# First block of a two-block transformer kernel: group norm and output projection in one stage, by pairs of chunks

## The chip, the cores and the metric

One core of a Trainium2 chip runs the whole kernel. The metric is the device time of one execution in microseconds (us), the median of several runs. Five engines work beside each other, each through its own list of instructions: TensorE (PE, with its weight loads as PEld), VectorE (DVE), ScalarE (ACT), GpSimd (POOL) and SyncE (SP), which here issues all the DMAs. They wait for each other on semaphores.

## The reference, cut to what matters

The first block works on 256 tokens of 1024 features. Three mixers give `y` (256 x 1024); `y` is normed in groups of 64 features, multiplied by a gain, and projected:

```python
y = jnp.concatenate([y_conv, y_sb, y_fox], axis=-1)
y = _rms(y.reshape(b, s, D_MIX // HEAD_DIM, HEAD_DIM)).reshape(b, s, D_MIX) * out_norm_g
x = x + gate1 * (y @ w_out)

h2 = rms_norm(x, norm2_g) * (1 + scale2) + shift2
return x + gate2 * moe_ffn(h2, router_w, router_b, w_mlp1, b_mlp1, w_mlp2, b_mlp2)
```

`_rms(y)` is `y / sqrt(mean(y*y) + 1e-6)`. Behind it come a mixture of 32 experts (`moe_ffn`) and a second block of two layers.

## The kernel before, in words

Features lie on the partitions: `self.h` holds `y` as 8 chunks of 128 features by 256 tokens, `self.res` the residual stream. The program is a row of stages (`stage()`, L240), each a block with one list of instructions per engine; a barrier stands between two stages, and no engine goes into the next before all have ended the one in hand. Within a stage the order of each engine is written out by hand, and counters on semaphores tie them.

The mixers end with a stage that turns `y` onto the partitions (`transposes`, L855: PE at L868, ACT at L882 and DVE at L892 copy from the banks of PSUM into `self.h`). Two stages follow.

**Group norm** (`group_norm`, L1550), four pairs of chunks, each 128 x 512. DVE squares all four pairs (L1560); PE multiplies each by a table that adds up halves of 64 partitions (L1580); DVE scales the sum and adds epsilon (L1565); ACT takes Ln (L1590) of all four pairs and then Exp(-0.5 x) (L1594); DVE multiplies each of the 8 chunks by its gain and its root (L1571, two a pair). PE also runs matmuls whose result nobody reads, two ahead of the sums and six behind them (`keep_warm`, L507, traced at L511).

**Output projection** (`out_project`, L1305, shared with the second block). Products are exact in parts: each weight and each input is split into a high part (rounded to fp32r) and the low rest, and three products (high x high, low x high, high x low) are added. `w_out` comes as four pieces of 1024 x 256 through a ring of four slots. ACT makes the high part of a piece (`split_high`, L528), DVE the low part (`split_low`, L537); in between, ACT makes the high part of the four pairs of inputs (`input_high`, L718) and DVE their low part (`input_low`, L724). The buffers of the split weights hold three pieces, so the fourth waits until the first is used up. PE runs output chunk g = 0 to 7 one after the other, over all 8 input chunks (L1324, 24 products each), after three unread matmuls. DVE adds each output chunk, times a gate, to `self.res` (L1358). SP issues two loads of expert weights (`moe_load`, L1635, 2 MB each) and then refills four slots of the ring (L421), each when the low part of its former piece is done.

Behind it stand `rms_modulate` (L659: squares, sum, root and scaling of `self.res`, four pieces of another weight on PE at L466, one more `moe_load`), the router (`route`, L1637) and the experts (`mixture`, L1870), whose weights stream through six slots of 2 MB: PE's use of a slot lets SP load the next (L1635, L1961).

Of the kernel before, what the change touches and what calls it, by code (L numbers as in the profile page):

```python
# [19 lines left out]
F32 = mybir.dt.float32  # L20
# [3 lines left out]
ALU = mybir.AluOpType  # L24
ACT = mybir.ActivationFunctionType
AX_X = mybir.AxisListType.X

P = 128
D = 1024
KC = D // P  # L30
S = 256
HD = 64
# [18 lines left out]
EPS_RMS = 1e-6  # L51
# [6 lines left out]
EARLY = [j for j in range(MOE_SLOTS) if not SHARED <= j < SHARED + RINGED]  # L58
# [162 lines left out]
class Builder:  # L221
# [34 lines left out]
    def allocate(self):  # L256
        nc = self.nc
# [59 lines left out]
        self.squares_added = self.counter("squares_added")  # L317
        self.centred = self.counter("centred")
        self.squared = self.counter("squared")
        self.norm_summed = self.counter("norm_summed")  # L320
        self.mean_ready = self.counter("mean_ready")
        self.variance_ready = self.counter("variance_ready")
# [1050 lines left out]
    def first_block(self):  # L1373
        nc = self.nc
        with ExitStack() as moe, ExitStack() as first:
            bufs = self.split_buffers("pr", 2, first, "right")
            self.opening("b_ada", "norm1_g", bufs)
            self.moe_landed = [self.counter(f"moe_landed{i}").sem for i in range(MOE_SLOTS)]
            self.moe_more = [self.sb("moe_ring", [P, 2 * KC, CW], ctx=moe)]
            self.mixers(bufs, first)  # L1380
            self.moe_more += [self.sb("moe_ring", [P, 2 * KC, CW], ctx=moe) for _ in range(2)]
            self.out_project(S, 1, False, ahead=lambda sp: [self.moe_load(sp, j, j % 2) for j in EARLY[1:3]])
            self.experts()

    def mixers(self, bufs, first):
        with ExitStack() as ctx:
# [23 lines left out]
            for h in range(HEADS):  # L1410
                heads.append(dict(q=[qk[0:HD, h, P * t:P * t + P] for t in range(2)], key=qk[0:HD, 6 + h, :],
                                  values=[tok_v(768, h, b) for b in range(2)], out=ytok[:, 0:2, HD * h:HD * h + HD]))
                for t in range(2):
# [4 lines left out]
            self.attention(heads, units, self.plan_rows([("b_ada", 1, 1, 4, KC), ("b_ada", 1, 2, 0, KC)], 6))  # L1418
            self.transposes([([ytok[:, t, P * (2 * i + c):P * (2 * i + c) + P] for c in range(2) for t in range(2)], P,
                              self.h[:, 2 + 2 * i:4 + 2 * i, 0:S]) for i in range(3)])  # L1420
            self.group_norm()

    def conv_and_gates(self, tok, conv, vpad, ctx):

# [122 lines left out]

        self.fox = fox

    def group_norm(self):  # L1550

        nc = self.nc
        with ExitStack() as ctx, self.stage() as block:
            sq = self.sb("gn_sq", [P, KC, S], ctx=ctx)

            @block.vector
            def _(dve):
                for c in range(4):
                    y = self.h[:, 2 * c:2 * c + 2, 0:S]
                    nc.vector.tensor_tensor(sq[:, 2 * c:2 * c + 2, :], y, y, ALU.mult)\  # L1560
                        .then_inc(self.dve_ready.sem, self.dve_ready.one())
                for c in range(4):

                    dve.wait_ge(self.pe_ready.sem, self.pe_ready.at(c + 1))
                    nc.vector.tensor_scalar(  # L1565
                        sq[:, 2 * c:2 * c + 2, :], self.bank[c][:, :].rearrange("p (c t) -> p c t", t=S),
                        1.0 / HD, EPS_RMS, ALU.mult, ALU.add).then_inc(self.dve_ready.sem, self.dve_ready.one())
                for c in range(4):
                    dve.wait_ge(self.act_ready.sem, self.act_ready.at(c + 1))
                    for k in (2 * c, 2 * c + 1):  # L1570
                        nc.vector.scalar_tensor_tensor(self.h[:, k, 0:S], self.h[:, k, 0:S],  # L1571
                                                       self.vec("out_norm_g")[:, k:k + 1], sq[:, k, :],
                                                       ALU.mult, ALU.mult)

            @block.tensor
            def _(pe):
                self.keep_warm(self.bank[4], 2, 512)
                for c in range(4):
                    pe.wait_ge(self.dve_ready.sem, self.dve_ready.at(c + 1))
                    nc.tensor.matmul(self.bank[c][:, :], self.tab("halves"),  # L1580
                                                       sq[:, 2 * c:2 * c + 2, :], start=True, stop=True)\
                                                           .then_inc(self.pe_ready.sem, self.pe_ready.one())
                self.keep_warm(self.bank[4], 6, 512)

            @block.scalar
            def _(act):
                for c in range(4):
                    v = sq[:, 2 * c:2 * c + 2, :]
                    act.wait_ge(self.dve_ready.sem, self.dve_ready.at(4 + c + 1))
                    nc.scalar.activation(v, v, ACT.Ln).then_inc(self.act_step.sem, self.act_step.one())  # L1590
                for c in range(4):
                    v = sq[:, 2 * c:2 * c + 2, :]
                    act.wait_ge(self.act_step.sem, self.act_step.count - 3 + c)
                    nc.scalar.activation(v, v, ACT.Exp, scale=-0.5)\  # L1594
                        .then_inc(self.act_ready.sem, self.act_ready.one())

    def experts(self):

# [1751 lines left out]
```

## Time and profile before

| what | value |
|---|---|
| median of 3 runs (lowest, highest) | 2418.26 us (2416.61, 2419.48) |
| the profiled execution's own time | 2415.14 us |
| its span, first to last instruction | 2413.3 us |
| PE busy | 2261.3 us (94%) |
| DVE, ACT, POOL busy | 936.5 us (39%), 637.1 us (26%), 111.8 us (5%) |
| mean granted clock of PE | 0.983 |

The profile is of one execution; its positions are us from the start of the span. A row of the timeline gives the start, the time from the start of the first to the end of the last instruction merged in it, the engine, the line, and the operation with its output and inputs; "x4" is four instructions in one row, and what stands in square brackets is the idle time in front of it and what ended it. An f32 matmul of this kernel leaves two records, an fp32r one leaves one. Records of PE overlap, so the step from one start to the next tells its rate.

### The profile page before, as it was taken

The page shows a single profiled execution, that of the slowest core. Times are in us where ns is not written, and L with a number is a line of the kernel's source. Part 1 is how long each engine was busy: PE and PEld are TensorE (multiplying, and loading weights), DVE is VectorE, ACT ScalarE, POOL GpSimd, SP SyncE. Part 2 cuts the span into 40 slices and gives each one's busy share as a digit, 9 for nine tenths or more (in the row PEclk, how much of TensorE's full clock was granted, in tenths as well). Part 3 has the DMA queues.
Part 4 walks back from the last instruction along what each step waited for, and adds up shares of the span by engine and source line. Part 5 has one row for each costly group of instructions (what it writes and reads, how often), then busy time and mean ns, then how long its engine had stood idle before and what let it go on. Part 6 is the DMA issues. An engine that isn't in the chain of part 4 may idle for free. (4 is left out here: it accounts for less than half of the span.)

```text
span 2413.3 us, 32516 instructions
## 1 busy us (share of the span) xinstructions
PE 2261.3 (94%) x13250; PEld 1442.3 (60%) x13250; DVE 936.5 (39%) x1709; ACT 637.1 (26%) x1020; POOL 111.8 (5%) x133
## 2 busy tenths in 40 slices
PE   7998999999999999999999988999999999889998
PEld 4856443433444444444478554668888878558997
DVE  3355321221111111111134556564344364566654
ACT  3333110100000000000052444342121253454333
POOL 0100000000000000000000024200000010111001
PEclk9999999999999999999999998999999999999999
DMA  9565899999999999999834434232332324445652
GB/s 337 147 255 208 331 404 428 428 429 428 427 429 429 428 429 428 428 429 428 360 119 144 140 123 158 70 88 83 100 105 83 101 78 162 140 148 143 182 175 88
DMA packets 198629, 605.91 MB, mean 251 GB/s; under 512 B 8672, under 2 KB 153056, under 8 KB 164736
## 3 DMA queue, kind: packets, MB, share of 16 engines
q1 hardware_dynamic: 198528, 604.48, 65.4%
q8 instruction: 74, 1.21, 0.2%
q14 instruction: 27, 0.22, 0.0%
HBM read 603.40 MB, written 1.05 MB: 250 GB/s over the span
## 5 line engine op out<-in xcount | busy, mean ns | idle before, releaser
L1961 PE MATMUL banks<-moe_ring,moe_x 128*64 128x512 f32 (+1 forms) x1920 | 351.1, 609 | 43.1 <-DMA moe_ring<-in_w_mlp 43.1
L1961 PEld LDWEIGHTS banks<-moe_ring,moe_x 128*64 128x64 f32 (+1 forms) x1920 | 117.2, 129 | 265.7 <-issue 264.9
L2173 DVE SCALAR_TENSOR_TENSOR res<-banks,mod,res 128x256 f32<-128x256 f32 x136 | 59.5, 479 | 519.7 <-PE banks L1982 501.8
L2527 PE MATMUL banks<-ff_xhi,ff_whi 128*128 128x512 f32 (+1 forms) x704 | 237.7, 338 | 7.9 <-DVE ff_xlo L2423 7.2
L2527 PE MATMUL banks<-ff_xhi,ff_wlo 128*128 128x512 f32 (+1 forms) x704 | 236.6, 336 | 0.0
L2527 PE MATMUL banks<-ff_xlo,ff_whi 128*128 128x512 f32 (+1 forms) x704 | 236.6, 336 | 0.0
L537 DVE TENSOR_TENSOR ff_wlo<-ring,ff_whi 128x2048 fp32r<-128x2048 f32 (+2 forms) x72 | 152.1, 2112 | 97.2 <-ACT ff_whi L528 94.7
L2066 ACT COPY moe_x<-banks 128x256 f32<-128x256 f32 x68 | 25.4, 373 | 597.3 <-PE banks L1921 597.3
L528 ACT CAST ff_whi<-ring 128x2048 fp32r<-128x2048 f32 (+2 forms) x72 | 126.8, 1761 | 124.8 <-PE banks L2559 118.3
L2527 PEld LDWEIGHTS banks<-ff_xhi,ff_whi 128*128 128x128 f32 x704 | 133.6, 190 | 25.2 <-DVE ff_xlo L2423 7.9
L2527 PEld LDWEIGHTS banks<-ff_xlo,ff_whi 128*128 128x128 f32 x704 | 133.6, 190 | 13.7
L2527 PEld LDWEIGHTS banks<-ff_xhi,ff_wlo 128*128 128x128 f32 x704 | 133.6, 190 | 13.6
L759 PE MATMUL banks<-pr_whi,pr_xhi 128*128 128x512 f32 (+3 forms) x336 | 125.8, 374 | 4.9 <-DVE pr_xlo L2423 4.9
L759 PE MATMUL banks<-pr_whi,pr_xlo 128*128 128x512 f32 (+3 forms) x336 | 125.1, 372 | 0.0
L759 PE MATMUL banks<-pr_wlo,pr_xhi 128*128 128x512 f32 (+3 forms) x336 | 125.1, 372 | 0.0
L537 DVE TENSOR_TENSOR pr_wlo<-ring,pr_whi 128x2048 fp32r<-128x2048 f32 (+1 forms) x34 | 75.8, 2229 | 123.4 <-ACT pr_whi L528 123.4
L2559 PE MATMUL banks<-ff_hid_hi,ff_whi 128*128 128x512 f32 (+1 forms) x352 | 119.2, 339 | 0.4 <-DVE ff_wlo L537 0.3
L2559 PE MATMUL banks<-ff_hid_lo,ff_whi 128*128 128x512 f32 (+1 forms) x352 | 118.3, 336 | 0.0
L2559 PE MATMUL banks<-ff_hid_hi,ff_wlo 128*128 128x512 f32 (+1 forms) x352 | 118.3, 336 | 0.0
L1961 PE MATMUL banks<-ring,moe_x 128*64 128x512 f32 (+1 forms) x640 | 113.3, 594 | 3.2 <-DMA ring<-in_w_mlp 3.2
L1973 PE MATMUL banks<-moe_ring,moe_hid 128*64 128x512 f32 (+1 forms) x640 | 113.3, 595 | 0.0
L1973 PE MATMUL banks<-ring,moe_hid 128*64 128x512 f32 (+1 forms) x640 | 113.3, 595 | 0.0
(444 smaller groups left out, 3448.5 us busy)
## 6 DMA issues: line engine op xcount, KB each, us to landing
moe_ring<-in_w_mlp SPq DMA_DIRECT2D x128, 2048.0 KB, 17.1
ring<-in_w_mlp SPq DMA_DIRECT2D x64, 2048.0 KB, 15.7
ring<-in_w_ada SPq DMA_DIRECT2D x64, 1024.0 KB, 5.0
ring<-in_w_ffn_in SPq DMA_DIRECT2D x88, 512.0 KB, 5.1
ring<-in_w_in SPq DMA_DIRECT2D x60, 512.0 KB, 4.9
ring<-in_w_out SPq DMA_DIRECT2D x24, 512.0 KB, 4.3
ring<-in_w_ffn_out SPq DMA_DIRECT2D x32, 384.0 KB, 3.2
front<-in_w_ada SPq DMA_DIRECT2D x8, 1024.0 KB, 16.4
```

Source lines behind the costliest of these rows:

```text
L528: self.nc.scalar.copy(self.piece(bufs[0], x % depth, kn, width), src)\
L537: self.nc.vector.tensor_tensor(self.piece(bufs[1], x % depth, kn, width), src, self.piece(bufs[0], x % depth, kn, width).bitcast(F32), ALU ...
L759: mm = nc.tensor.matmul(target(g, out), a, b, start=(k == 0 and term == 0), stop=(k == KC - 1 and term == 2))
L1961: mm = nc.tensor.matmul(u_bank[o][c:c + n_cols, :], x[:, 2 * kk + r, c:c + n_cols], self.moe_piece(2 * kk + m)[:, at:at + 512], start=Fals ...
L1973: mm = nc.tensor.matmul(y_bank[o][c:c + n_cols, :], hid[:, 4 * half + r, c:c + n_cols], self.moe_piece(KC + 2 * half + m)[:, at:at + 512], ...
L2066: nc.scalar.copy(dst, misc(half)[:, 0:PAIR * k].rearrange("p (k c) -> p k c", k=k))\
L2173: return nc.vector.scalar_tensor_tensor(r, source, self.mod[:, 5, d, 0:1], r, ALU.mult, ALU.add)
L2527: mm = nc.tensor.matmul(bank[:, 0:width], w[:, k, :], xp[:, k, :], start=(k == 0 and term == 0), stop=(k == KC - 1 and term == 2))
L2559: mm = nc.tensor.matmul(self.bank[d][:, 0:width], w[:, k - k0, :], hp[:, k, :], start=(k == 0 and term == 0), stop=(k == fp - 1 and term = ...
```

## The change

`group_norm` goes, and a new `norm_out_project` does norm and projection of the first block in one stage (the second block keeps `out_project`). What it issues:

- POOL: a memset of a 128 x 1 epsilon, then the squares of pairs 2 and 3. DVE: the squares of pairs 0 and 1.
- ACT makes the high part of the first weight piece at the start of the stage, DVE the low part after its squares.
- ACT takes Ln straight from PSUM, with scale 1/64 and epsilon as bias; DVE's step in between is gone. Ln, Exp and the inputs' high parts are interleaved by pairs.
- DVE: gain and root of pairs 0 to 2, low part of pair 0, gain and root of pair 3, low parts of pairs 1 to 3, then low parts of weight pieces 1 and 2.
- PE: one unread matmul, the four sums, four unread matmuls; then output chunks 0 and 1 together, pair by pair of inputs; then output chunks 2 to 7 as before.
- ACT makes the high parts of weight pieces 1 to 3 after all inputs. SP's two expert loads and four refills start with the new stage.

```diff
-            self.out_project(S, 1, False, ahead=lambda sp: [self.moe_load(sp, j, j % 2) for j in EARLY[1:3]])
+            self.norm_out_project(lambda sp: [self.moe_load(sp, j, j % 2) for j in EARLY[1:3]])
...
-            self.group_norm()
...
+    def norm_out_project(self, ahead):
...
+            def square(eng, c):
+                eng.tensor_tensor(pair(sq, c), pair(self.h, c), pair(self.h, c), ALU.mult)\
+                    .then_inc(self.squares[c].sem, self.squares[c].one())
+
+            @block.gpsimd
+            def _(pool):
+                nc.gpsimd.memset(eps[:, :], EPS_RMS).then_inc(self.pool_ready.sem, self.pool_ready.one())
+                for c in (2, 3):
+                    square(nc.gpsimd, c)
+
+            @block.tensor
+            def _(pe):
+                def products(g, c):
+                    i, c0 = g // 2, P * (g % 2)
+                    hi, lo = (b[:, i % 3, :, c0:c0 + P] for b in bufs)
+                    for k in (2 * c, 2 * c + 1):
+                        for term, (wp, xp) in enumerate(((hi, xhi), (lo, xhi), (hi, xlo))):
+                            mm = nc.tensor.matmul(self.bank[g][:, 0:S], wp[:, k, :], xp[:, k, :],
+                                                  start=(k == 0 and term == 0), stop=(k == KC - 1 and term == 2))
+                    return mm
+
+                self.keep_warm(self.bank[3], 1, 512)
+                for c in range(4):
+                    pe.wait_ge(self.squares[c].sem, self.squares[c].at(1))
+                    nc.tensor.matmul(self.bank[4 + c][:, :], self.tab("halves"), pair(sq, c), start=True, stop=True)\
+                        .then_inc(self.pe_ready.sem, self.pe_ready.one())
+                self.keep_warm(self.bank[3], 4, 512)
+                pe.wait_ge(self.lo_ready.sem, self.lo_ready.at(1))
+                for c in range(4):
+                    pe.wait_ge(self.xlo_ready.sem, self.xlo_ready.at(c + 1))
+                    for g in range(2):
+                        mm = products(g, c)
+                        if c == 3:
+                            mm.then_inc(self.sums_ready.sem, self.sums_ready.one())
+                for g in range(2, KC):
+                    pe.wait_ge(self.lo_ready.sem, self.lo_ready.at(g // 2 + 1))
+                    for c in range(4):
+                        mm = products(g, c)
+                    mm.then_inc(self.sums_ready.sem, self.sums_ready.one())
+
+            @block.scalar
+            def _(act):
+                def log(c):
+                    act.wait_ge(self.pe_ready.sem, self.pe_ready.at(c + 1))
+                    nc.scalar.activation(pair(sq, c), self.bank[4 + c][:, :].rearrange("p (c t) -> p c t", t=S), ACT.Ln,
+                                         bias=eps[:, 0:1], scale=1.0 / HD).then_inc(self.act_step.sem, self.act_step.one())
...
+                def high(c):
+                    act.wait_ge(self.dve_ready.sem, self.dve_ready.at(c + 1))
+                    nc.scalar.copy(pair(xhi, c), pair(self.h, c)).then_inc(self.xhi_ready.sem, self.xhi_ready.one())
+
+                self.split_high(act, bufs, n, 0)
+                act.wait_ge(self.pool_ready.sem, self.pool_ready.at(1))
+                log(0)
+                log(1)
+                root(0)
+                log(2)
+                root(1)
+                log(3)
+                root(2)
+                high(0)
+                root(3)
+                for c in range(1, 4):
+                    high(c)
+                for i in range(1, 4):
+                    self.split_high(act, bufs, n, i)
+
+            @block.vector
+            def _(dve):
...
+                for c in range(2):
+                    square(nc.vector, c)
+                self.split_low(dve, bufs, n, 0, 1)
+                for c in range(3):
+                    norm(c)
+                low(0)
+                norm(3)
+                for c in range(1, 4):
+                    low(c)
+                for i in range(1, 3):
+                    self.split_low(dve, bufs, n, i, i + 1)
+                for g in range(KC):
+                    dve.wait_ge(self.sums_ready.sem, self.sums_ready.at(g + 1))
+                    r = self.res[:, g, 0:S]
+                    nc.vector.scalar_tensor_tensor(r, self.bank[g][:, 0:S], self.mod[:, 2, g, 0:1], r, ALU.mult, ALU.add)\
+                        .then_inc(self.res_ready.sem, self.res_ready.one())
+                    if g == 1:
+                        self.split_low(dve, bufs, n, 3, 4)
+
+            @block.sync
+            def _(sp):
+                ahead(sp)
+                self.refill(sp, 4)
```

`root(c)` is Exp(-0.5 x) of the pair on ACT; `norm(c)` the two multiplications by gain and root on DVE, after `root(c)`; `low(c)` the low part of the input pair, after `high(c)`.

## Rows read from the trace of the kernel before

**Rows 1.** Page, part 5: experts' first products (busy, mean ns | idle before, releaser).

```profile
L1961 PE MATMUL banks<-moe_ring,moe_x 128*64 128x512 f32 (+1 forms) x1920 | 351.1, 609 | 43.1 <-DMA moe_ring<-in_w_mlp 43.1
```

**Rows 2.** Stretches: length, busy of PE, PEld, DVE, ACT, POOL, clock, DMA, GB/s.

```profile
214.10:237.50 23.40, 23.27 (x192) 23.07 (x192) 11.57 (x14) 4.53 (x3) 0.00 (x0) 1.00 0.71 301
262.00:269.70 7.70, 7.70 (x50) 5.86 (x49) 4.24 (x27) 1.49 (x4) 0.00 (x0) 1.00 0.60 240
```

**Rows 3.** Timeline of PE: norm, then the first and the last product.

```profile
198.21 1.96 PE L511 MATMUL banks<-tables 128*128 128x512 f32 x4 [0.98 <-PEq L242]
200.00 3.60 PE L1580 MATMUL banks<-gn_sq,tables 128*128 128x512 f32 x8
203.43 5.31 PE L511 MATMUL banks<-tables 128*128 128x512 f32 x12
...
214.11 0.36 PE L1324 MATMUL banks<-op_xhi,op_whi 128*128 128x256 f32 x1 [2.13 <-DVE op_xlo L724]
...
237.10 0.28 PE L1324 MATMUL banks<-op_xlo,op_whi 128*128 128x256 f32 x1
```

**Rows 4.** Timeline of DVE over both stages.

```profile
198.21 2.50 DVE L1560 TENSOR_TENSOR gn_sq<-h 128x512 f32<-128x512 f32 x4 [0.69 <-PEq L242]
201.06 0.69 DVE L1565 TENSOR_SCALAR gn_sq<-banks 128x512 f32<-128x512 f32 x1 [0.35 <-PE banks L1580]
...
205.54 3.26 DVE L1571 SCALAR_TENSOR_TENSOR h<-h,vecs,gn_sq 128x256 f32<-128x256 f32 x8 [1.22 <-ACT gn_sq L1594]
211.07 2.29 DVE L537 TENSOR_TENSOR op_wlo<-ring,op_whi 128x2048 fp32r<-128x2048 f32 x1 [2.27 <-ACT op_whi L528]
213.28 2.49 DVE L724 TENSOR_TENSOR op_xlo<-h,op_xhi 128x512 fp32r<-128x512 f32 x4
...
237.42 0.48 DVE L1358 SCALAR_TENSOR_TENSOR res<-banks,mod,res 128x256 f32<-128x256 f32 x1 [2.39 <-PE banks L1324]
```

**Rows 5.** Timeline of ACT over both stages.

```profile
201.78 0.63 ACT L1590 ACTIVATE gn_sq<-gn_sq 128x512 f32<-128x512 f32 x1 [3.94 <-DVE gn_sq L1565]
...
204.90 2.17 ACT L1594 ACTIVATE gn_sq<-gn_sq 128x512 f32<-128x512 f32 x4
209.14 1.90 ACT L528 CAST op_whi<-ring 128x2048 fp32r<-128x2048 f32 x1 [2.07 <-PEq L242]
210.94 2.17 ACT L718 CAST op_xhi<-h 128x512 fp32r<-128x512 f32 x4
```

**Rows 6.** Timeline of SP's DMA issues.

```profile
209.12 0.82 SPq L1635 DMA_DIRECT2D moe_ring<-in_w_mlp  x2
213.39 11.40 SPq L421 DMA_DIRECT2D ring<-in_w_ada  x4
238.25 0.33 SPq L1635 DMA_DIRECT2D moe_ring<-in_w_mlp  x1
...
276.95 0.80 SPq L1635 DMA_DIRECT2D moe_ring<-in_w_mlp  x2
```

**Rows 7.** Timeline of POOL alone, in the convolution's stage.

```profile
109.05 0.10 POOL L1442 MEMSET b_vpad<- 128x4 f32 x1 [107.78 <-POOLq L242]
109.23 1.28 POOL L1444 TENSOR_TENSOR b_vpad<-b_conv 128x512 f32<-128x512 f32 x1
```

**Rows 8.** Timeline of POOL and DVE side by side, second block.

```profile
1406.83 1.12 POOL L2953 TENSOR_TENSOR b_tok<-gl_near,gl_cum 128x512 f32<-128x512 f32 x1 [12.76 <-POOLq L242]
1406.84 1.65 DVE L2953 TENSOR_TENSOR b_tok<-gl_near,gl_cum 128x512 f32<-128x512 f32 x1 [5.72 <-PEq L242]
...
1407.90 1.61 POOL L2953 TENSOR_TENSOR b_tok<-gl_near,gl_cum 128x512 f32<-128x512 f32 x1
1408.42 1.64 DVE L2953 TENSOR_TENSOR b_tok<-gl_near,gl_cum 128x512 f32<-128x512 f32 x1
```

**Rows 9.** Timeline of ACT: a copy out of PSUM.

```profile
196.39 0.59 ACT L882 COPY h<-banks 128x512 f32<-128x512 f32 x1 [4.15 <-PE banks L868]
```

**Rows 10.** Convolution's stage: PE's first products (timeline), then a stretch, columns as rows 2.

```profile
109.09 1.03 PE L1473 MATMUL banks<-vecs,h 128*128 128x6 f32 x8 [0.77 <-PEq L242]
...
112.00:114.00 2.00, 2.00 (x5) 0.97 (x5) 1.79 (x3) 0.25 (x2) 2.00 (x3) 0.50 0.00 0
```

More of the change, by code:

```diff
@@ L319, in allocate @@
         self.squared = self.counter("squared")
+        self.squares = [self.counter(f"squares{c}") for c in range(4)]
         self.norm_summed = self.counter("norm_summed")
@@ L1548, in conv_and_gates, with root @@
         self.fox = fox
-    def group_norm(self):
+    def norm_out_project(self, ahead):
         nc = self.nc
+        n = self.plan_use([2] * 4)
         with ExitStack() as ctx, self.stage() as block:
+            bufs = self.split_buffers("op", 3, ctx)
+            xhi, xlo = self.split_input("op", ctx, S)
             sq = self.sb("gn_sq", [P, KC, S], ctx=ctx)
+            eps = self.sb("gn_eps", [P, 1], ctx=ctx)
+            pair = lambda buf, c: buf[:, 2 * c:2 * c + 2, 0:S]
+            def square(eng, c):
[40 more added lines that the diff above has]
+                                         bias=eps[:, 0:1], scale=1.0 / HD).then_inc(self.act_step.sem, self.act_step.one())
+                def root(c):
+                    act.wait_ge(self.act_step.sem, self.act_step.at(c + 1))
+                    nc.scalar.activation(pair(sq, c), pair(sq, c), ACT.Exp, scale=-0.5)\
+                        .then_inc(self.act_ready.sem, self.act_ready.one())
+                def high(c):
[16 more added lines that the diff above has]
+                    self.split_high(act, bufs, n, i)
@@ L1556, in _ @@
             @block.vector
             def _(dve):
[L1558 to L1567, printed above, removed]
@@ L1568, in _, with norm @@
-                for c in range(4):
+                def norm(c):
                     dve.wait_ge(self.act_ready.sem, self.act_ready.at(c + 1))
                     for k in (2 * c, 2 * c + 1):
[L1571 to L1595, printed above, removed]
+                        op = nc.vector.scalar_tensor_tensor(self.h[:, k, 0:S], self.h[:, k, 0:S],
+                                                            self.vec("out_norm_g")[:, k:k + 1], sq[:, k, :],
+                                                            ALU.mult, ALU.mult)
@@ new lines, in norm, with low @@
+                    op.then_inc(self.dve_ready.sem, self.dve_ready.one())
+                def low(c):
+                    dve.wait_ge(self.xhi_ready.sem, self.xhi_ready.at(c + 1))
+                    nc.vector.tensor_tensor(pair(xlo, c), pair(self.h, c), pair(xhi, c).bitcast(F32), ALU.subtract)\
+                        .then_inc(self.xlo_ready.sem, self.xlo_ready.one())
+                for c in range(2):
+                    square(nc.vector, c)
+                self.split_low(dve, bufs, n, 0, 1)
```

## The prediction

> **What bounds the kernel now.** I read the page first: PE is busy 94% of the span, and its largest wait is 43.1 us for expert weights [rows 1]. Those waits come later than the change; what is to be shown is that time saved ahead of the experts is not lost in them. Then the timeline of each engine from the barrier at 198.2 us to the end of the projection. PE looks busy there, but all of it up to the first product is four sums and unread matmuls: the barrier opens at 198.21, the first product starts at 214.11, waiting for the low part of the first input pair, and the last starts at 237.10 [rows 3]. From 214.11 on PE is the limit: 192 products in 23.1 us at full clock [rows 2, 3], 0.12 us each. So the two stages are 15.9 us of preparation and 23 us of products, and only the preparation can shrink.
>
> The preparation is a relay. DVE squares four pairs (0.69 us alone, a step of 0.60 in a row), scales each sum for 0.69, waits for Ln and Exp of all pairs, multiplies eight chunks in 3.26 [rows 4]. Then a barrier; ACT's high part of the weight, 1.90; the low part on DVE, 2.29 from 211.07; the inputs' low parts from 213.28; the product 0.83 after that [rows 3 to 5].
>
> **The change, part by part.** All positions below use 198.21 as start; of a row of several instructions I use the mean step.
>
> *PE ahead.* One unread matmul instead of two. An f32 matmul takes 0.86 (3.43 for four sums, 200.00 to 203.43 [rows 3]); the first began 0.07 late, so PE is free at 199.14, and pair 0, squared by 198.9, is summed then. Its result is usable 1.06 after its start (200.00 to DVE at 201.06 [rows 3, 4]).
>
> *Squares on two engines.* POOL needs about 0.18 for the memset and 1.28 for a square of this size alone [rows 7], with DVE squaring at the same time. The same pair of operations, two inputs from SBUF on both engines, stands side by side in the second block, and they take turns [rows 8]. POOL ran 1.12, DVE's first took 1.65 instead of 0.69, POOL's second 1.61, DVE's second 1.64. A waiting POOL operation ended 1.02 after DVE's (1408.49 to 1409.51), a waiting DVE one 0.55 after POOL's (1409.51 to 1410.06). So: pair 0 on DVE ends 198.89; pair 2 on POOL, blocked until then, 199.91; pair 1 on DVE 200.46; pair 3 on POOL 201.48. The low part of weight piece 0 asks at 200.5, behind POOL's pair 3, and pays its 2.29 less 0.14 from there: 203.63. Bounds for the whole collision: nothing (then DVE is through at 202.4, ACT's 1.90 from 198.2 plus 2.29), and the other order, in the second rival.
>
> A rule speaks against this part. The Trainium skill, GPSIMD Engine Reference, Engine selection, sends elementwise multiplication of a tile to VectorE, as GpSimd is about twice as slow. With all four squares on DVE (2.50, until 200.71 [rows 4]) the low part would end at 203.0 and the same steps as below give a first product near 206.2, 7.9 us earlier than before. So by the rule the split of the squares costs some 0.8 us.
>
> *Sums and roots.* PE follows the squares in order: pair 1 at 200.5, pair 2 at 201.36, pair 3 at 202.22; results at 201.56, 202.42 and 203.28. Four unread matmuls (3.44) keep PE until 206.5. DVE's scaling, four times 0.69 on the path of each pair, is gone: ACT reads PSUM with scale and bias. No row has Ln from PSUM; nearest are Ln from SBUF at 0.63 [rows 5] and a copy out of PSUM at 0.59 [rows 9]. I take 0.63; at 0.59 or at 0.70 the end of the relay does not move, since DVE is later. Bias and scale I cost at nothing for the same reason. ACT then runs Ln 0 from 200.2, Ln 1 from 201.6, Exp 0 until 202.8, Ln 2, Exp 1 until 203.8, Ln 3 until 204.4, Exp 2 until 204.9 (0.52 to 0.61 each [rows 5]), the high part of pair 0 until 205.5, Exp 3 until 206.0.
>
> *DVE to the first product.* From 203.63: pairs 0 and 1 times gain and root, four at 0.41 [rows 4], until 205.3; pair 2 (root there since 204.9) until 206.1; the low part of pair 0 from 206.12; the product 0.83 after its start, as now: **206.95**. PE is free from its unread matmuls 0.45 us before. DVE is last, ACT a little earlier, PE's filler next.
>
> *Products behind.* Output chunks 0 and 1 together take 12 products a pair of inputs, 1.44 us. DVE gives the low parts of pairs 1 to 3 at about 208.3, 208.9 and 209.5, each in time. Chunk 2 needs weight piece 1: ACT, after the last high part (208.2), 1.90, until 210.1, DVE 2.25, until 212.35, while PE is through with 48 products at 212.7. That is covered by 0.35 us only; if DVE or ACT slip more, PE waits by the excess. Piece 2 follows at 214.6 (needed at 218.5). Piece 3 waits for the end of chunks 0 and 1, as now, ends near 217.8 and is needed at 224.2. DVE's first two residual additions sit between, at 0.48 each, off the path.
>
> *Moved DMAs.* The expert loads go out at 198.2 instead of 209.12, the four ring refills at about 203.6, 212.4, 214.6 and 217.8 instead of from 213.39 on [rows 6]. They cost nothing: DMA is only 71% busy between 214 and 237.5 [rows 2], all must land before the next stage, and they get earlier against its start. SP waits in that list, and nothing else is behind it.
>
> *Removed.* One barrier, unread matmuls, four scalings: inside the 15.9.
>
> **The sum.** 214.11 - 206.95 = 7.16; I take 7.1. The products then run 23 us as now and the residual ends 0.8 behind the start of the last [rows 3, 4]. The saving passes on whole: each later step starts from a barrier. The experts' DMA queue does not hold it, as DMA is 60% busy from 262 to 269.7 [rows 2] with slots full, and its stream starts again when PE gives a slot free at 276.95 [rows 6]. Against the profiled execution's own 2415.14 us that is 2408.0; the median of the runs shown is 2418.26, 3.1 above it, so **2411.2** on the median. A measurement of this kernel can tell some 0.2%, 4.84 us, from no change.
>
> **Rivals.**
> - *No collision.* If squares of a tile with itself don't block each other, DVE ends the weight at 202.4, Exp 2 ends at 204.4, and the product starts at 206.05: 8.05 saved, 2410.2. For it: the input of a square is one tile, not two as there. Against: that collision as the trace has it [rows 8]. 0.12.
> - *The weight goes first.* If DVE's low part (2.29) gets in ahead of POOL's pair 3, that square ends at 203.8, its sum starts then, the filler keeps PE until 208.2: 5.9 saved, 2412.4. Against: the one that waited longer went next [rows 8]. 0.10.
> - *It doesn't reach the end*, or products do not advance with the norm: a wait of the experts or for piece 1 eats most of it. For it: 43.1 us of waits for weights [rows 1]. Against: see the sum. 0 to 4 saved, 2414.3 to 2418.3. 0.10.
> - *Slower: the clock.* PE has less filler (5 unread matmuls for 11), and pauses near 200 and 206.6. In the convolution's stage, full of 6-column products, the granted clock fell to 0.50, the lower of its two levels, 1.2 GHz [rows 10], though PE counted as busy. At that rate a product takes 0.24, so each us of the low level costs 0.5: 14 us of it eat the saving, 24 us, the whole projection, make it slower by 0.2%. All 192 at 0.24 is 23 more, less 7: 2434. Against: new pauses are shorter than today's 0.98 and 2.13, with clock 1.00 behind them [rows 2, 3]. 0.03; one short dip within the forecast would cost 1 to 2 us.
>
> **How the numbers follow.** The forecast, with the turns as they stand: 0.65. Forecast and first two rivals (0.87) all save over 4.84, by 1 to 3 us; the runs before scatter by 1.7 below and 1.2 above their median, which puts about 0.06 of that under the bound. Faster 0.81, same 0.15, slower 0.04. Range: 2410.2 less 1.7 is 2408.5 below; above, 2412.4 plus 1.2 and a short dip, 2415.2. What is left out is most of the last two rivals.
>
> **What would show it.** DVE's second square and the low part of weight piece 0 stretched to about 1.6 and 3.1 us, POOL's squares to about 1.5 each; the first product about 8.75 us after the stage opens (15.9 now), released by the low part of pair 0; no gap of PE before output chunk 2; 192 products at 0.12. Wrong if the first product is released by PE's filler, if PE stops before chunk 2, or if the experts' wait for weights grows by what was saved.

## The result and the profile after

The changed kernel takes 2404.67 us (median of 5 runs, 2403.92 to 2406.01), the kernel before 2418.26 us (5 runs, 2414.53 to 2426.95). The ratio is 0.9942 [0.9924, 0.996]: faster, by 13.6 us where 7.1 were forecast, and below the range (2408.5). Both kernels were run again beside the experiments. The changed one gave 0.9958 [0.9938, 0.9977] in 12 runs (median 2410.29) and 0.9963 [0.9948, 0.9978] in 5 (median 2403.73). The forecast's ratio, 2411.2 / 2418.26 = 0.9971, is outside the first interval and inside the two later ones. Over all runs, the 129 of the kernel before (shared by the experiments, copies among them) have a mean of 2418.4 us and the 22 of the changed one 2407.6 us: **10.8 us, give or take 1.1** (one standard error, here and below). By these means about 3 of the 13.6 us were the luck of five runs, and 3.7 more than was forecast, give or take 1.1, remain to be explained.

The profiled execution of the changed kernel has a time of its own of 2404.13 us and a span of 2402.3 us, 11.0 less than the one before. The lines that answer to [rows 3 to 6] are these; a row's first two numbers are its start and its length in us. PE, from the opening of the joined stage on:

```profile
195.58 1.10 PE L512 MATMUL banks<-tables 128*128 128x512 f32 x2 [0.98 <-PEq L242]
196.51 1.02 PE L1585 MATMUL banks<-gn_sq,tables 128*128 128x512 f32 x2
197.77 2.84 PE L1585 MATMUL banks<-gn_sq,tables 128*128 128x512 f32 x6 [0.24 <-DVE gn_sq L1562]
200.45 3.60 PE L512 MATMUL banks<-tables 128*128 128x512 f32 x8
203.99 0.36 PE L1578 MATMUL banks<-op_xhi,op_whi 128*128 128x256 f32 x1
```

DVE, from its squares to the first line of the next stage:

```profile
195.58 2.14 DVE L1562 TENSOR_TENSOR gn_sq<-h 128x512 f32<-128x512 f32 x2 [0.69 <-PEq L242]
197.64 3.12 DVE L538 TENSOR_TENSOR op_wlo<-ring,op_whi 128x2048 fp32r<-128x2048 f32 x1
200.68 2.56 DVE L1638 SCALAR_TENSOR_TENSOR h<-h,vecs,gn_sq 128x256 f32<-128x256 f32 x6
203.16 0.68 DVE L1645 TENSOR_TENSOR op_xlo<-h,op_xhi 128x512 fp32r<-128x512 f32 x1
...
227.30 0.48 DVE L1662 SCALAR_TENSOR_TENSOR res<-banks,mod,res 128x256 f32<-128x256 f32 x1 [2.39 <-PE banks L1578]
228.53 2.77 DVE L675 TENSOR_TENSOR h<-res 128x256 f32<-128x256 f32 x8 [0.75 <-PEq L242]
```

ACT and POOL at the opening, and SP's issues:

```profile
195.55 1.90 ACT L529 CAST op_whi<-ring 128x2048 fp32r<-128x2048 f32 x1 [0.33 <-PEq L242]
197.64 0.69 ACT L1605 ACTIVATE gn_sq<-banks,gn_eps 128x512 f32<-128x512 f32 x1 [0.19 <-PE banks L1585]
```

```profile
195.54 0.10 POOL L1567 MEMSET gn_eps<- 128x1 f32 x1 [63.79 <-POOLq L242]
195.59 3.02 POOL L1562 TENSOR_TENSOR gn_sq<-h 128x512 f32<-128x512 f32 x2
```

```profile
195.53 0.82 SPq L1710 DMA_DIRECT2D moe_ring<-in_w_mlp  x2
200.79 14.18 SPq L422 DMA_DIRECT2D ring<-in_w_ada  x4
```

Read from the opening: the first product comes 203.99 - 195.58 = 8.41 us after it (15.90 in [rows 3]). POOL's squares end at 3.03, the low part of weight piece 0 at 5.18, the low part of input pair 0 starts at 7.58, and the product starts 0.83 behind that, as before (214.11 - 213.28 [rows 3, 4]), with no idle time of PE ahead of it. The expert loads leave at the opening.

Two profiles are too few to say where 11 us went, so the table uses three of each kernel. A stage runs from one named instruction to the next: the opening is DVE's first square, "next stage" is DVE's first row of L675 (L674 before), the experts run from their first product to the start of the last matmul that puts their results back.

| us | before: the profile shown, copy 1, copy 2 | changed: the profile shown, copy 1, copy 2 | difference of the means |
|---|---|---|---|
| opening to first product | 15.90, 18.01, 18.20 | 8.41, 9.97, 8.42 | -8.4 |
| first product to next stage | 24.18, 25.64, 25.67 | 24.54, 24.53, 24.53 | -0.6 |
| next stage to experts | 31.47, 30.86, 31.34 | 30.56, 30.31, 30.22 | -0.9 |
| experts | 942.32, 942.37, 942.31 | 940.57, 940.61, 940.59 | -1.7 |
| ahead of the opening | 198.2, 202.7, 195.9 | 195.6, 204.0, 196.3 | -0.3 |
| behind the experts | 1201.3, 1203.8, 1205.4 | 1202.6, 1203.5, 1201.1 | -1.1 |

The first four rows add up to 11.6 us less, near the 10.8 of the runs. What stands ahead of the opening varies by 7 and 8 us within a kernel, what stands behind the experts by 4 and 2, more than the kernels differ there; that the part ahead was 2.6 us shorter in the first profile after than in the one before lies within that scatter.

### The profile page after: what moved, and what is told of

The parts are those of the page before. It is cut to its first block and busy times, and to the rows that moved or that the text cites. A ratio compares the mean times of both kernels' runs of the same rounds, so it can differ in the third digit from the quotient of the medians.

```text
span 2402.3 us, 32476 instructions
## 1 busy us (share of the span) xinstructions
PE 2259.5 (94%) x13238; PEld 1442.2 (60%) x13238; DVE 936.7 (39%) x1703; ACT 637.2 (27%) x1020; POOL 117.0 (5%) x136
```

## The experiments

Four theories stand in the expectations. **S**: the gain is in the joined stage alone, and what exceeds it is scatter of the runs. **F**: the loads issued earlier also shorten the router and the experts. **E**: the kernel before runs a stretch of its last experts at the lower clock, the changed one doesn't. **W**: PE's pauses ahead of the products of the kernel before bring the lower clock to the products themselves. Of the kernels below, none leaves out a part of the output; the unread matmuls that are added or taken away give nothing that is used.

### Both kernels again (c_before, c_after, c_before2, c_after2)

No edit.

> The kernel before once more, unchanged, timed against itself. Theory S (the stage gives 7.4 us, the other 6 us of the 13.6 are scatter, above all of where PE's clock is granted at its lower level): the runs spread over 5 us or more and their median lies between 2411 and 2420; the profile shows the norm opening at another place than 198.2 us by 1 to 3 us, with other stretches at the lower clock. Theory F (the change also shortens what lies behind its stage by 3 to 6 us): the median is within 2 us of 2418 and the scatter is small beside 6 us.

> The changed kernel once more, unchanged. Theory S: a ratio to before nearer to 0.997 (7.4 us) than to 0.9942, median 2406 to 2411; the stage from opening to first product is 8.4 to 8.5 us again, the part ahead of the stage differs from 195.6 us. Theory F: again 12 to 14 us faster, median 2403 to 2406.

> The kernel before again, for more runs and a third profile. Open is whether the 2 us by which the changed kernel gains more than its stage are real. Theory S (the stage alone, 7.1 us, the rest by chance of where the lower clock falls): experts 940.6 or 942.4 us as chance has it, router 30.2 to 31.5. Theory E (the kernel before always has a stretch at the lower clock in the experts' last pair): 942.3 again.

> The changed kernel again. Theory S: pooled over all runs the means come to 7 to 9 us apart; experts 940.6 or 942.4. Theory E: 9.5 to 11 us apart, experts 940.6 again.

The copies of the kernel before gave 1.0001 [0.9985, 1.0016] (12 runs, median 2419.42) and 1.0016 [1.0001, 1.003] (9 runs, 2419.62); those of the changed one are given above. Their profiles are in the table, and two things stand out. First, in copy 1 and copy 2 of the kernel before the opening to the first product takes 2.1 and 2.3 us longer than in the profile that the prediction rests on, and the products take 1.5 longer. The stretches say why. Columns: window, its length, busy time (and instructions) of PE, PEld, DVE, ACT, POOL, granted clock, DMA share, GB/s. First the profile shown, some 4 us ahead of the first product and the 6 us from there:

```profile
210.11:214.06 3.95, 1.87 (x5) 0.56 (x3) 2.99 (x3) 3.95 (x6) 0.00 (x0) 1.00 0.97 328
214.11:220.11 6.00, 6.00 (x50) 6.00 (x51) 6.00 (x6) 2.61 (x2) 0.00 (x0) 1.00 1.01 429
```

Copy 1 of the kernel before, the same two stretches, and ahead of them the 8 us from the opening:

```profile
202.69:210.69 8.00, 8.00 (x14) 3.52 (x15) 5.04 (x8) 1.87 (x3) 0.00 (x0) 0.73 0.01 3
216.70:220.65 3.95, 1.86 (x5) 0.56 (x3) 3.00 (x3) 3.95 (x6) 0.00 (x0) 0.99 0.97 336
220.70:226.70 6.00, 6.00 (x38) 6.00 (x39) 6.00 (x6) 2.60 (x2) 0.00 (x0) 0.73 1.02 433
```

Copy 2 of the kernel before, the two stretches:

```profile
210.06:214.01 3.95, 1.88 (x5) 0.57 (x3) 2.99 (x3) 3.95 (x6) 0.00 (x0) 1.00 1.00 336
214.06:220.06 6.00, 6.00 (x38) 6.00 (x38) 6.00 (x6) 2.61 (x2) 0.00 (x0) 0.72 1.02 433
```

The changed kernel's first profile:

```profile
199.99:203.94 3.95, 3.95 (x10) 1.52 (x8) 3.93 (x9) 3.95 (x9) 0.00 (x0) 1.00 1.04 442
203.99:209.99 6.00, 6.00 (x51) 6.00 (x51) 5.31 (x7) 4.64 (x4) 0.00 (x0) 1.00 0.91 389
```

Ahead of the products, PE in the kernel before is busy for 1.87 of 3.95 us: three unread matmuls, and then 2.13 idle [rows 3]. In two of its three profiles the 6 us behind that idle time ran at a mean clock of 0.72 or 0.73, part of them at 1.2 GHz, with 38 products where full clock gives 50. In the changed kernel PE is busy for all 3.95 us, and the products ran at 1.00 in all three profiles. The norm's own dip (0.73 in copy 1) is found in both kernels: copy 1 of the changed one needed 9.97 us to the first product, with 4.2 us of it at the lower clock, where the two others needed 8.41 and 8.42.

Second, the experts take 942.3 us or 940.6, each within 0.06 in three profiles, and S has no place for that.

The router's 0.9 us can be read from the same profiles. In it PE waits once, for the last slice of another weight. The kernel before, and the changed one:

```profile
258.11 1.06 PE L466 MATMUL banks<-ring,cond_pair 128*32 128x512 f32 x8 [1.58 <-DMA ring<-in_w_ada]
```

```profile
247.44 1.06 PE L467 MATMUL banks<-ring,cond_pair 128*32 128x512 f32 x8 [0.67 <-DMA ring<-in_w_ada]
```

That wait is 1.58, 0.94 and 1.45 us in the three profiles of the kernel before and 0.67, 0.42 and 0.32 in those of the changed one. Less the wait, the way from the next stage to the experts is 29.9 us in every one of the 14 profiles of this document, so the wait is the whole difference.

### No unread matmuls ahead of the products (k_filler), more of them in the kernel before (b_warm)

In the changed kernel, behind the four sums:

```diff
-                self.keep_warm(self.bank[3], 4, 512)
```

In the kernel before, ahead of the products of the first block:

```diff
-                self.keep_warm(self.bank[7], 3, 512)
+                self.keep_warm(self.bank[7], 5 if ahead else 3, 512)
```

> The changed kernel without the four unread matmuls between the sums and the first product, so that PE stands idle from 4.9 to 8.4 us after the stage opens. If DVE's low part of the first pair is what starts the products, the first product stays at 8.4 us; if the unread matmuls held it, it comes earlier. If they are needed for the clock, the products or the stage behind run some time at the lower clock and the 24.5 us from first product to the next stage grow by 1 to 7; otherwise 24.5 and no difference in the total.

> The kernel before with five instead of three unread matmuls ahead of its first product in the first block, so that PE pauses 0.6 us there and not 2.1. Theory W (that pause draws the lower clock at the first products, in two of three profiles of the kernel before and in all three changed kernels that paused there, at a cost of 1.5 us): first product at 15.9 us after the norm opens where the clock is high, the first 6 us of products at clock 1.00, 24.2 us from first product to the next stage, and a mean over the runs 1 to 2 us under that of the kernel before. Theory S (chance): the lower clock again at the first products in some two of three, the same mean within 1 us.

`k_filler` gave 0.9974 [0.9957, 0.9991] (12 runs, median 2410.55); its mean is 6.5 us (give or take 1.3) under the runs of the kernel before beside it. Its products start 9.52 us after the opening, 3.2 of them at the lower clock, and then need 26.01 to the next stage instead of 24.53. The two stretches:

```profile
204.20:208.15 3.95, 0.62 (x2) 0.00 (x0) 3.34 (x8) 3.95 (x9) 0.00 (x0) 1.00 1.07 454
208.20:214.20 6.00, 6.00 (x38) 6.00 (x39) 5.32 (x7) 4.62 (x4) 0.00 (x0) 0.72 0.75 314
```

The fence shows what W says: taken away, the four unread matmuls, which nobody waits for, leave PE busy for 0.62 of 3.95 us, and the products behind run at 0.72. The price is 26.01 - 24.53 = 1.5 us in the products. The runs lose more, 10.8 - 6.5 = 4.3 us; the profile has 9.52 - 8.41 = 1.1 of it ahead of the products, and 1.7 in the experts, which take 942.33 here.

`b_warm` is the other half. PE is busy for 3.58 of 3.95 us, idle for 0.41 only, and the products run at 1.00, 15.90 us behind the opening and 24.18 to the next stage:

```profile
207.85 4.53 PE L511 MATMUL banks<-tables 128*128 128x512 f32 x10 [0.42 <-PEq L242]
212.79 0.36 PE L1324 MATMUL banks<-op_xhi,op_whi 128*128 128x256 f32 x1 [0.41 <-DVE op_xlo L724]
```

```profile
208.80:212.75 3.95, 3.58 (x9) 1.32 (x7) 3.00 (x3) 3.95 (x6) 0.00 (x0) 1.00 0.94 332
212.80:218.80 6.00, 6.00 (x50) 6.00 (x51) 6.00 (x6) 2.61 (x2) 0.00 (x0) 1.00 1.00 427
```

Its time is 0.9995 [0.9979, 1.001] (12 runs, median 2416.81), its mean 1.6 us below the 17 runs beside it, give or take 1.6. That is the direction and the size of W, but the interval takes in nothing at all, and one of three profiles of the kernel before shows full clock there too. So W is shown by `k_filler`, in the changed kernel, and the other profiles bear it out: with PE busy for 0.34 to 1.88 of the 3.95 us ahead of the products, the 6 us behind had a mean clock of 0.72 or 0.73 in five profiles of six (`u_split` and `u_scale`, below, among them); with 3.58 us or more it was 1.00 in all eight. That two unread matmuls more would have won a microsecond before is not settled.

### The loads at their old place (l_dma)

```diff
             def _(sp):
+                sp.wait_ge(self.xlo_ready.sem, self.xlo_ready.at(1))
                 ahead(sp)
```

> The changed kernel with SP waiting for the first pair's low part before it issues the two expert loads and the four refills, so that they go out some 8.4 us after the stage opens (the kernel before: 10.9; the changed one: at its opening). Theory S (nothing behind the stage is shortened by the change): nothing moves; router, from its stage's opening to the first expert product, 30.3 to 30.9 us, the experts 940.6 or 942.4 us by where a stretch at the lower clock falls in their last pair. Theory F (earlier loads make router and experts shorter): router 30.9 to 31.5 us, experts 942.3 us, 2 us slower than the changed kernel at equal clock.

0.9965 [0.9953, 0.9977] (12 runs, median 2406.66). SP issues the two loads 8.3 us after the opening, just ahead of the products (the kernel before: 10.9 after the opening, 5.0 ahead of the products [rows 3, 6]):

```profile
204.64 0.82 SPq L1711 DMA_DIRECT2D moe_ring<-in_w_mlp  x2
205.50 10.23 SPq L422 DMA_DIRECT2D ring<-in_w_ada  x4
```

The first product still comes at 8.42, the router takes 30.20 us and the experts 940.74. F falls: the early loads are worth nothing, as the prediction had costed them, and neither the shorter router nor the shorter experts hang on them.

### A late first product in the changed kernel (h_hold)

```diff
-                self.keep_warm(self.bank[3], 4, 512)
+                self.keep_warm(self.bank[3], 13, 512)
```

> The changed kernel with 13 instead of 4 unread matmuls ahead of the first product (7.7 us more on PE, so the first product starts some 16.2 us after the stage opens, against 15.9 before the change; everything else of the change stays, the early DMAs too). Theory S: as slow as before within 0.1% in the pooled runs, first product at 16.0 to 16.4 us after opening. Theory F: still 3 to 6 us (0.12 to 0.25%) faster than before.

With nine more unread matmuls, PE itself releases the first product:

```profile
205.43 11.32 PE L512 MATMUL banks<-tables 128*128 128x512 f32 x26
216.18 0.68 PE L1578 MATMUL banks<-op_xhi,op_whi 128*128 128x256 f32 x1
```

It comes 16.74 us after the opening (3.3 of them at the lower clock), 0.6 us earlier than in the mean of the kernel before, 17.37. The ratio is 0.9987 [0.9971, 1.0002] (12 runs, median 2414.81): giving the stage's gain back gives nearly all back, which is what S wants. The mean, however, stays 3.0 us (give or take 1.1) below the runs beside it, and the profile has the same two parts that S lacks: no low clock in the products (24.86) and the short experts (940.72). With the router (30.58) and the first product, its four rows lie 3.2 us under the means of the kernel before.

### The parts of the stage, one by one (u_split, u_scale, u_advance, d_squares)

`u_split` puts the split of weight piece 0 back behind the norm (with the high and low parts of all input pairs behind it), `u_scale` gives the scaling of the sums back to DVE, `u_advance` lets output chunk 0 alone advance with the norm, and `d_squares` gives all four squares to DVE.

`u_split`, on ACT and DVE:

```diff
-                self.split_high(act, bufs, n, 0)
...
                 root(2)
-                high(0)
                 root(3)
-                for c in range(1, 4):
+                self.split_high(act, bufs, n, 0)
+                for c in range(4):
                     high(c)
...
-                self.split_low(dve, bufs, n, 0, 1)
-                for c in range(3):
+                for c in range(4):
                     norm(c)
-                low(0)
-                norm(3)
-                for c in range(1, 4):
+                self.split_low(dve, bufs, n, 0, 1)
+                for c in range(4):
                     low(c)
```

`u_scale`, on DVE behind the low part of weight piece 0 (ACT's Ln then reads `sq`, with no scale and no bias):

```diff
+                for c in range(4):
+                    dve.wait_ge(self.pe_ready.sem, self.pe_ready.at(c + 1))
+                    nc.vector.tensor_scalar(pair(sq, c), self.bank[4 + c][:, :].rearrange("p (c t) -> p c t", t=S),
+                                            1.0 / HD, EPS_RMS, ALU.mult, ALU.add).then_inc(self.dve_step.sem, self.dve_step.one())
```

`u_advance`, on PE:

```diff
-                    for g in range(2):
-                        mm = products(g, c)
...
+                    mm = products(0, c)
...
-                for g in range(2, KC):
+                for g in range(1, KC):
```

`d_squares`, on POOL and DVE:

```diff
-                for c in (2, 3):
-                    square(nc.gpsimd, c)
...
-                for c in range(2):
+                for c in range(4):
                     square(nc.vector, c)
```

> The changed kernel with the first weight piece split where it was before, behind the norm (ACT's high part after the last root, DVE's low part after the last gain). By the rows of the changed kernel: the last root ends at 7.15 us after opening (its ACT list less the high part), high part until 9.05, low part on DVE until 11.35, low part of pair 0, first product at 12.2 instead of 8.41: this part of the change is worth some 3.8 us. If the split were hidden either way, 8.4 to 9.

> The changed kernel with DVE's scaling of the four sums put back ahead of Ln (four times 0.6 to 0.69 us on DVE, after the low part of the first weight piece). By its rows: scalings until 7.7 us after opening, Ln, Exp and gains behind them, first product at 11.5 instead of 8.41. If DVE has room for them, 8.4 to 9.

> The changed kernel with only output chunk 0 advancing with the norm, chunk 1 behind it. The pairs' low parts come 0.7 to 1.4 us apart and chunk 0 has 0.72 us of products a pair: PE waits some 0.6 us between pairs; first product at 8.4 again, from there to the next stage 25.1 instead of 24.5 us. If two chunks ahead are worth more (PE also waiting for piece 1), 25.5 or more.

> The changed kernel with all four squares on DVE, none on POOL. If the taking of turns between POOL and DVE costs what the trace shows (low part of the first weight piece ended 5.2 us after opening), it now ends at 4.75 and the first product starts near 8.05 us after opening instead of 8.41. If POOL's help is worth its turns, it starts later than 8.41. The total can tell neither: under 0.5 us of 2400.

| kernel | ratio, runs, median us | opening to first product | to next stage | to experts | experts |
|---|---|---|---|---|---|
| u_split | 0.9987 [0.9976, 0.9998], 10, 2413.99 | 13.79 (4.4 at low clock) | 26.02 | 30.56 | 942.39 |
| u_scale | 0.9973 [0.9961, 0.9985], 10, 2411.30 | 11.31 | 25.66 | 30.96 | 942.27 |
| u_advance | 0.9954 [0.9939, 0.9969], 5, 2407.99 | 8.42 | 25.15 | 30.39 | 940.51 |
| d_squares | 0.9959 [0.9943, 0.9974], 12, 2410.72 | 7.91 | 24.53 | 30.91 | 940.80 |

Added up and set against the means of the kernel before, these four columns say 3.3, 5.9, 11.6 and 11.9 us faster; the means of the runs say 3.0, 5.9, 11.7 and 9.4, give or take 1.0 to 1.6.

**The split of the weight** is the largest part. Its first product comes 5.4 us later than in the changed kernel, 4.4 of the way at the lower clock. That stretch adds about 1.6 us (copy 1 of the changed kernel, with 4.2 us of it, was 1.56 longer than copy 2), so some 3.8 us are the part's own. **The scaling** is worth 11.31 - 8.41 = 2.9 us; DVE spends 2.47 on it, between the low part of the weight and the first multiplication:

```profile
199.25 3.12 DVE L538 TENSOR_TENSOR op_wlo<-ring,op_whi 128x2048 fp32r<-128x2048 f32 x1
202.29 2.47 DVE L1652 TENSOR_SCALAR gn_sq<-banks 128x512 f32<-128x512 f32 x4
204.78 0.88 DVE L1637 SCALAR_TENSOR_TENSOR h<-h,vecs,gn_sq 128x256 f32<-128x256 f32 x2
```

In both kernels PE idles again ahead of the products, and both pay for it a second time in the clock. Their two stretches, u_split and u_scale:

```profile
211.88:215.83 3.95, 0.34 (x1) 0.00 (x0) 3.32 (x4) 3.95 (x6) 0.00 (x0) 1.00 0.45 191
215.88:221.88 6.00, 6.00 (x38) 6.00 (x39) 6.00 (x5) 2.61 (x2) 0.00 (x0) 0.72 0.68 218
```

```profile
204.49:208.44 3.95, 1.16 (x3) 0.19 (x1) 3.61 (x9) 3.95 (x9) 0.00 (x0) 1.00 0.99 421
208.49:214.49 6.00, 6.00 (x38) 6.00 (x39) 5.32 (x7) 4.63 (x4) 0.00 (x0) 0.72 0.47 195
```

**Two chunks at a time** are worth 0.6 us: with one, PE is done with pair 0 before pair 1 has its low part. **POOL's share of the squares** costs instead of helping. With all four on DVE the low part of the weight takes its 2.29 again, ends 4.70 us after the opening instead of 5.18, and the first product comes 0.5 us earlier:

```profile
196.87 2.50 DVE L1562 TENSOR_TENSOR gn_sq<-h 128x512 f32<-128x512 f32 x4 [0.69 <-PEq L242]
199.28 2.29 DVE L538 TENSOR_TENSOR op_wlo<-ring,op_whi 128x2048 fp32r<-128x2048 f32 x1
```

The trace shows that half microsecond; the runs can't tell `d_squares` from the changed kernel.

### The experts' 1.7 us

All 14 profiles fall into two sets. In seven (the three of the kernel before, `b_warm`, `u_split`, `u_scale`, `k_filler`) the experts take 942.3 to 942.5 us; in the other seven (the three of the changed kernel, `h_hold`, `l_dma`, `u_advance`, `d_squares`) 940.5 to 940.8. The last 60 us of the experts tell them apart, with a mean clock of 0.97 in each of the first set and 1.00 in each of the second. The kernel before, and the changed one:

```profile
1152.10:1212.10 60.00, 54.87 (x250) 25.38 (x246) 13.78 (x40) 6.60 (x14) 0.00 (x0) 0.97 0.88 355
```

```profile
1139.70:1199.70 60.00, 54.87 (x258) 25.41 (x254) 13.84 (x40) 6.59 (x14) 0.00 (x0) 1.00 0.91 367
```

The loss is one such stretch: 60 x 0.03 = 1.8 us. It is its place that costs, not the number of them. Each of the 14 profiles has six to eight short stretches at the lower clock within its experts, in both sets; copy 2 of the kernel before took 942.31 us with six and `u_split` 942.39 with eight. In the first set one of them begins 905.7 to 906.8 us behind the experts' first product, in the second none begins later than 847.3. The kernel before, from 905.7 on; the changed one at the same place, and at its last such stretch:

```profile
1175.50:1181.50 6.00, 6.00 (x22) 2.26 (x23) 0.00 (x0) 0.00 (x0) 0.00 (x0) 0.72 1.01 431
```

```profile
1164.80:1170.80 6.00, 6.00 (x30) 2.41 (x31) 0.00 (x0) 0.00 (x0) 0.00 (x0) 1.00 1.00 426
1046.00:1052.00 6.00, 4.79 (x16) 1.85 (x18) 1.31 (x7) 0.00 (x0) 0.00 (x0) 0.72 1.00 426
```

So far the profiles agree with E: in three of three the kernel before has the late stretch, in three of three the changed one does not. But the stretches lie elsewhere in each profile of one kernel (the first comes 142, 261 and 261 us behind the experts' first product in the three of the kernel before), and three variants of the changed kernel have the late one too. That the change itself moves it is therefore not shown; with three profiles of each, chance stays a rival. What decides it is not settled. It is not the place of the loads (`l_dma`), not a late first product (`h_hold`), and not a low clock in the projection's products (the profile shown of the kernel before, and `b_warm`, had none and belong to the 942 set).

## Why the prediction was wrong, and where it was right

**What bounds the stage: right.** PE up to the first product is unread matmuls, sums and waiting; the preparation shrank and the 23 us of products did not. From the first product to the start of the last residual addition it took 227.30 - 203.99 = 23.31 us, as before (237.42 - 214.11 [rows 3, 4]).

**Squares and their collision: right.** Counted from the opening, as all times here: POOL through at 3.03 (3.27 forecast), its squares took 1.57 and 1.48 (about 1.5 forecast), DVE's second 1.53 (about 1.6); the low part of weight piece 0 in 3.12 (some 3.1), ending at 5.18 (5.42). The rival without a collision and the one in which the weight goes first are both out. The rule against the split was right too: the Trainium skill, GPSIMD Engine Reference, Engine selection, gives elementwise work to VectorE, and `d_squares` agrees with 0.5 us, where the prediction had put 0.8 (its own steps give 206.3, not 206.2, and so 0.6).

**Ln from PSUM, scale and bias: right in effect.** 0.68 to 0.69 instead of the 0.63 taken, and DVE stayed the later one, so the relay did not move.

**DVE to the first product: right.** Low part of pair 0 at 7.58 (7.91 forecast), first product at 8.41 (8.74), released by that low part. PE's filler ended at about that moment, though (204.05 by its row), not 0.45 ahead of it.

**Products behind, and moved DMAs: right.** No gap ahead of chunk 2, full rate throughout, and `l_dma` shows that the early loads cost and bring nothing. The next stage opens 0.36 us later against the first product than before (24.54 for 24.18), which the prediction had not seen.

**The sum: wrong.** The step that failed is "I take 7.1 ... The saving passes on whole". It was made against one execution whose stage ran at full clock, 15.90 and 24.18 us, as though that were the kernel's usual time, and it weighed the clock as a loss of the change alone: today's pause of 2.13 us it took to have "clock 1.00 behind" it, which holds in that profile and not in the two others (0.72 and 0.73). The measured terms:
- At full clock in both kernels the stage gave 15.90 - 8.41 = 7.5, less 0.36 behind: 7.1, exactly the term of the sum.
- But the kernel before needed 17.4 and 25.2 us on the mean of its three profiles, the changed one 8.9 and 24.5. Stage and products together are worth 9.1 us (17.37 - 8.93 and 25.16 - 24.53), and 2 of them are the clock. One is the products': PE idled for 2.13 us ahead of them [rows 3], and in two of three profiles they took 1.5 us longer behind it. The change fills that pause, which the prediction counted as filler taken away ("5 unread matmuls for 11") and so with the wrong sign. That a pause ahead of products draws the low clock is shown by `k_filler`; how often the kernel before pays is known from three profiles only. The other is the norm's own dip, in two of three profiles before and in one of three after, which can be chance.
- The experts gave 1.7 us more, by the clock at their end. This was no term of the sum at all. Its cause is open.
- The router stage was 0.9 us shorter on the mean, all of it PE's wait for the last slice of another weight. The prediction had no term for it. Why the slice comes earlier is open: in `l_dma`, with the refills issued late, the wait is 0.29.

**The median: a scatter that was read too small.** The prediction put the runs' scatter at 1.7 below and 1.2 above, from three runs. The 129 runs reach from 2411.29 to 2428.29. They go with the mean clock that a run lists (124 of the 129 do): before, 30 runs near 0.977 have a mean of 2424.5 us, 46 at 0.980 2418.7, 48 at 0.983 2414.1; after, 4, 6 and 12 runs at nearly the same clocks 2415.6, 2409.2 and 2404.1. At like clock the two kernels are 9 to 10 us apart. So the range's lower end, 1.7 below the rivals' best case, was the second step that failed: with that scatter a median of five runs can fall 3 us under the mean, as here. A sum of 10.8 instead of 7.1 gives 2407.5 on the median; the measured 2404.67 lies that much lower still.

## What to carry to other kernels

Cost a stage from several profiles of the kernel, or say at which clock it ran: here one profile at full clock hid 1.5 us in the products and 2 us in the norm, which the two others paid. Look at what PE does in the few microseconds ahead of a stage full of products; a pause there can be paid once as waiting and again in the products, so a change that closes it can be worth more than the wait that it takes away: four unread matmuls that nobody waits for were worth 1.5 us in the products here. Handing half of an elementwise step to POOL won nothing here, where DVE had two inputs from SBUF to read at the same time: without it the first product came 0.5 us earlier.

## What was not expected of the hardware

- The first 6 us of products at a mean clock of 0.72 behind 3.95 us in which PE was busy for 0.34 to 1.16 us, in three kernels out of three, and of 0.72 or 0.73 behind 1.86 to 1.88 us in two profiles out of three; with 3.58 us or more, 1.00 in eight profiles of eight. The Trainium skill, TensorE: Matmul & The Clock Gate, HAM oscillation, describes a kernel that waits for data between groups of matmuls and runs parts at the lower clock; the kind agrees, but its waits are of some 3 to 5 us. Here a single pause of 2.13 us was enough in two profiles of three, which the section does not describe, and the measurement decides.
- POOL's squares of one tile with itself collide with DVE's as two-tile operations do: DVE's 128x2048 low part took 3.12 us beside them and 2.29 without. The Trainium skill, SBUF — State Buffer, Who interferes with whom, says that a VectorE instruction with two inputs from SBUF contends with GpSimd's reads; the trace agrees with these two numbers.
- The experts, 942 us of matmuls and weight loads far behind the change, ended 1.7 us earlier or later by one short stretch at the lower clock in their last 60 us, the same one of the two in all three profiles of a kernel; the five to eight others in each profile cost nothing that shows.
